# A decoder trunk's first stage: X turned after the first modulation column, weight units split between the chunks of X, router weights loaded later

## The diff under test

X gets a semaphore of its own (`x_in`), and TensorE waits for it and for one modulation column before it turns X; the second column is waited for ahead of chunk 6, whose bank holds it. The gate biases and the router weights are loaded behind the six weight units that fill the ring, and the router's rounding and rest come behind the eight chunks. ScalarE and VectorE process one of the first four weight units behind every second chunk of X in layer 0.

```diff
@@ -1402,15 +1402,15 @@
 
             for m in range(2 * DC):
                 mod_load_first(sp, m)
-            sp.dma_start(X[:, :, :], x_d).then_inc(x_load, 16)
+            sp.dma_start(X[:, :, :], x_d).then_inc(sem("x_in"), 16)
+            for s in range(RING):
+
+                m = max(m for m in range(2 * DC) if m % RING == s)
+                sp.wait_ge(modw_used, m + 1)
+                load(sp, s, 0, w_in[0, :, 2 * (s % 4):2 * (s % 4) + 2, 512 * (s // 4):512 * (s // 4) + 512], 2, 512)
             for l in range(NL):
                 sp.dma_start(BF[:, l, :], a["b_fgate"][l:l + 1, :].to_broadcast([P, HEADS])).then_inc(x_load, 16)
             sp.dma_start(RW[:, :, :], a["router_w"][0].rearrange("(k p) e -> p k e", p=P)).then_inc(x_load, 16)
-            for s in range(RING):
-
-                m = max(m for m in range(2 * DC) if m % RING == s)
-                sp.wait_ge(modw_used, m + 1)
-                load(sp, s, 0, w_in[0, :, 2 * (s % 4):2 * (s % 4) + 2, 512 * (s // 4):512 * (s // 4) + 512], 2, 512)
             for l in range(NL):
                 b = BASE[l]
                 for c in range(5):
@@ -1554,8 +1554,6 @@
             act.copy(VCOL[:, :], PS[:, 0, DC:32]).then_inc(vcol, 1)
             act.wait_ge(vrow_t, 2)
             act.copy(NCOL[:, :], PS[:, 1, 0:64]).then_inc(vcol, 1)
-            act.wait_ge(x_load, 16 * 4)
-            act.copy(RWH[:, :, :], RW[:, :, :]).then_inc(sem("router_rounded"), 1)
             for l in range(NL):
                 b = BASE[l]
                 if l:
@@ -1569,6 +1567,11 @@
                 for k in range(DC):
                     te_scale(act, TE["h1", l] + k, 0, k, T, *((NMC[:, 1, j, k:k + 1] for j in range(2)) if l else
                                                           (scale_col(0, 0, k), shift_col(0, 0, k))))
+                    if l == 0 and k % 2:
+                        round_unit(act, b + k // 2, 0)
+                if l == 0:
+                    act.wait_ge(x_load, 16 * 3)
+                    act.copy(RWH[:, :, :], RW[:, :, :]).then_inc(sem("router_rounded"), 1)
 
                 def z_take(c):
                     for i in range(TC):
@@ -1596,7 +1599,7 @@
                         ins.then_inc(z_out, 1)
                 for c in range(5):
                     for u in range(4):
-                        if l == 0 or c:
+                        if c:
                             round_unit(act, b + 4 * c + u, 0, 2 * win_cols(c))
                     if c:
                         z_take(c - 1)
@@ -1724,19 +1727,22 @@
             mod_sum(dv, 1)
             mod_take(dv, 0, 4)
             mod_take(dv, 1, 6)
-            dv.wait_ge(sem("router_rounded"), 1)
-            dv.tensor_tensor(RWL[:, :, :], RW[:, :, :], RWH[:, :, :].bitcast(fp32), SUB).then_inc(sem("router_split"), 1)
             for l in range(NL):
                 b = BASE[l]
                 if l:
                     ln_dve(dv, 1, None, lambda i: dv.wait_ge(sem("ffn_t"), i + 1))
                 for k in range(DC):
                     te_split(dv, TE["h1", l] + k, 0, k, T)
+                    if l == 0 and k % 2:
+                        rest_unit(dv, b + k // 2, 0)
                 if l:
                     affine(dv, 1, TE["h1", 1] + 8)
+                else:
+                    dv.wait_ge(sem("router_rounded"), 1)
+                    dv.tensor_tensor(RWL[:, :, :], RW[:, :, :], RWH[:, :, :].bitcast(fp32), SUB).then_inc(sem("router_split"), 1)
                 for c in range(5):
                     for u in range(4):
-                        if l == 0 or c:
+                        if c:
                             rest_unit(dv, b + 4 * c + u, 0, 2 * win_cols(c))
                         for q in MOD_WHEN[l, c]:
                             mod_sum(dv, q, range(2 * u, 2 * u + 2))
@@ -1904,8 +1910,8 @@
             pe.transpose(PS[:, 1, 0:64], NROW[:, :], CST[0:64, C_ID:C_ID + 64]).then_inc(vrow_t, 1)
             mod_reduce(pe, 0, 4)
             mod_reduce(pe, 1, 6)
-            pe.wait_ge(mod_out, 2)
-            pe.wait_ge(x_load, 16 * 4)
+            pe.wait_ge(mod_out, 1)
+            pe.wait_ge(sem("x_in"), 16)
             pe.wait_ge(vcol, 2)
             for l in range(NL):
                 b = BASE[l]
@@ -1921,6 +1927,8 @@
                     turn_x(pe, 1)
                 else:
                     for k in range(DC):
+                        if k == 6:
+                            pe.wait_ge(mod_out, 2)
                         te_transposes(pe, TE["h1", 0] + k, k, [X[:, i, k * P:(k + 1) * P] for i in range(TC)])
                 for c in range(5):
                     n = win_cols(c)
```

More of the change, by code:

```diff
@@ L1404, in _ @@
                 mod_load_first(sp, m)
-            sp.dma_start(X[:, :, :], x_d).then_inc(x_load, 16)
-            for l in range(NL):
-                sp.dma_start(BF[:, l, :], a["b_fgate"][l:l + 1, :].to_broadcast([P, HEADS])).then_inc(x_load, 16)
-            sp.dma_start(RW[:, :, :], a["router_w"][0].rearrange("(k p) e -> p k e", p=P)).then_inc(x_load, 16)
+            sp.dma_start(X[:, :, :], x_d).then_inc(sem("x_in"), 16)
             for s in range(RING):
@@ L1413, in _ @@
                 load(sp, s, 0, w_in[0, :, 2 * (s % 4):2 * (s % 4) + 2, 512 * (s // 4):512 * (s // 4) + 512], 2, 512)
+            for l in range(NL):
+                sp.dma_start(BF[:, l, :], a["b_fgate"][l:l + 1, :].to_broadcast([P, HEADS])).then_inc(x_load, 16)
+            sp.dma_start(RW[:, :, :], a["router_w"][0].rearrange("(k p) e -> p k e", p=P)).then_inc(x_load, 16)
             for l in range(NL):
```

## The computation

```python
    c_act = jax.nn.silu(c)
    for layer in range(DEPTH):
        mod = c_act @ w_mod[layer] + b_mod[layer]
        shift1, scale1, gate1, shift2, scale2, gate2 = [m[:, None, :] for m in jnp.split(mod, 6, axis=-1)]
        h = x * (1.0 + scale1) + shift1
        y = _hybrid_mixer(h, w_in[layer], ...)      # begins with z = h @ w_in
        x = _layer_norm(ALPHA * x + (1.0 + gate1) * y, ln1_g[layer], ln1_b[layer])
        h = x * (1.0 + scale2) + shift2
        ...                                         # dense SwiGLU, or in layer 1 the router and experts
        x = _layer_norm(ALPHA * x + (1.0 + gate2) * y, ln2_g[layer], ln2_b[layer])
```

## Baseline

| | |
|---|---|
| time, median of 3 (lowest, highest) | 2708.17 us (2700.54, 2713.48) |
| the profiled execution: time, span | 2702.74 us, 2700.9 us |
| TensorE matmul busy | 2386.2 us, 88% of the span |
| VectorE, ScalarE, GpSimd busy | 1677.3, 1207.7, 282.0 us |
| mean granted TensorE clock | 0.940 |
| HBM traffic over the span | 192 GB/s |
| load of X: issued at, until landing | 23.39 us, 9.4 us |
| load of the router weights: issued at, until landing | 24.92 us, 11.2 us |

### Its profile

One profiled execution on the slowest core, in us unless ns is written; L12 is line 12 of the kernel. 1 busy time (PEld: TensorE's weight loads), 2 busy tenths in 40 slices (PEclk: granted clock), 3 DMA queues, 4 the chain that ended last, 5 costly groups with the idle time before them and its releaser, 6 DMA issues. The chain is left out here.

```text
span 2700.9 us, 34411 instructions
## 1 busy us (share of the span) xinstructions
PE 2386.2 (88%) x12168; PEld 2037.6 (75%) x12169; DVE 1677.3 (62%) x1901; ACT 1207.7 (45%) x1644; POOL 282.0 (10%) x290
## 2 busy tenths in 40 slices
PE   4988999999979789489999799959999996999991
PEld 4777778888767677368787699948999986878781
DVE  6545677644475455668989745542334345989894
ACT  2235532222232454267778644422222223778782
POOL 1230038400011300100000000000000000000004
PEclk9979999999989799689999899979999997999996
DMA  9627225433245212279999866632333324999993
GB/s 337 216 79 274 77 74 186 138 94 96 73 145 213 65 32 63 98 270 370 359 359 384 310 199 195 195 119 81 106 109 109 93 93 164 371 350 384 353 370 117
DMA packets 231585, 521.30 MB, mean 193 GB/s; under 512 B 18092, under 2 KB 43794, under 8 KB 231440
## 3 DMA queue, kind: packets, MB, share of 16 engines
q1 hardware_dynamic: 211248, 448.47, 48.3%
q0 software_dynamic: 19648, 69.00, 7.4%
q10 hardware_dynamic: 544, 2.10, 0.2%
HBM read 488.05 MB, written 29.36 MB: 192 GB/s over the span
## 5 line engine op out<-in xcount | busy, mean ns | idle before, releaser
L193 DVE TENSOR_TENSOR WL<-RAW,WH 128x1024 fp32r<-128x1024 f32 (+1 forms) x802 | 1001.2, 1267 | 462.6 <-ACT WH L187 434.6
L187 ACT CAST WH<-RAW 128x1024 fp32r<-128x1024 f32 (+1 forms) x802 | 828.9, 1050 | 769.2 <-PE PS L1126 271.2
L1126 PE MATMUL PS<-HTH,WH 128*128 128x224 f32 (+1 forms) x896 | 290.3, 324 | 14.8 <-DVE HTL L226 6.5
L1126 PE MATMUL PS<-HTL,WH 128*128 128x224 f32 (+1 forms) x896 | 289.2, 323 | 0.0
L1126 PE MATMUL PS<-HTH,WL 128*128 128x224 f32 (+1 forms) x896 | 289.2, 323 | 0.0
L966 PE MATMUL PS<-WH,HTH 128*128 128x512 f32 x672 | 268.3, 399 | 18.7 <-PEq L295 12.9
L966 PE MATMUL PS<-WH,HTL 128*128 128x512 f32 x672 | 264.0, 393 | 0.0
L966 PE MATMUL PS<-WL,HTH 128*128 128x512 f32 x672 | 263.4, 392 | 0.0
L1126 PEld LDWEIGHTS PS<-HTH,WH 128*128 128x128 f32 x896 | 172.3, 192 | 24.8 <-issue 17.7
L1126 PEld LDWEIGHTS PS<-HTH,WL 128*128 128x128 f32 x896 | 172.2, 192 | 7.1
L1126 PEld LDWEIGHTS PS<-HTL,WH 128*128 128x128 f32 x896 | 172.1, 192 | 7.1
(11 more groups left out here) (285 smaller groups left out, 4211.1 us busy)
## 6 DMA issues: line engine op xcount, KB each, us to landing
RAW<-in_exp_w_gate SPq DMA_DIRECT2D x224, 512.0 KB, 5.2
RAW<-in_exp_w_up SPq DMA_DIRECT2D x224, 512.0 KB, 5.1
RAW<-in_exp_w_down SPq DMA_DIRECT2D x224, 512.0 KB, 5.1
MODW<-in_w_mod POOLq DMA_DIRECT2D x80, 512.0 KB, 5.7
RAW<-in_w_in SPq DMA_DIRECT2D x32, 512.0 KB, 6.0
expert_rows<-ZERO SPq DMA_DIRECT2D x4, 4096.0 KB, 27.6
RAW<-in_ffn_w_gate SPq DMA_DIRECT2D x22, 512.0 KB, 4.1
RAW<-in_ffn_w_up SPq DMA_DIRECT2D x22, 512.0 KB, 3.7
```

Of the source, the lines that this page charges most:

```text
L187: eng.copy(WH[s][:, 0:n], RAW[s][:, 0:n]).then_inc(rounded, 1)
L193: eng.tensor_tensor(WL[s][:, 0:n], RAW[s][:, 0:n], WH[s][:, 0:n].bitcast(fp32), SUB).then_inc(split, 1)
L1126: ins = eng.matmul(o, wt[s][:, f:f + P], xt[:, k, 0:N], start=(k == 0 and j == 0 and (not small or fc % 2 == 0)), stop=(k == DC - 1 and j ...
```

## Measured

Run time stayed within half a per cent, down by 0.34%.

| | before | after |
|---|---|---|
| time, median of 20 (lowest, highest) | 2706.65 us (2700.54, 2719.15) | 2698.37 us (2692.95, 2707.97) |
| ratio, 95% interval | | 0.9966 (0.9958 to 0.9975) |
| the profiled execution: time, span | 2702.74, 2700.9 us | 2705.19, 2703.4 us |
| mean granted TensorE clock | 0.940 | 0.939 |

The ratio stands for a gain of 9.2 us of 2706.65, with an interval of 6.8 to 11.4 us; the two medians are 8.3 us apart. The two profiled executions stand the other way round: that of after is one of its slower ones, that of before one of its faster ones. So the stage is read first, and the span later.

A forecast was written before the change was run, and what follows sets the result against it. VectorE's eight chunks ahead of the first weight unit were taken to hold the projection's start, then the turn's end; clock and modulation sums cancel. 2708.2 - 7 = 2701 us, range 2693 to 2709.

The forecast's parts named there:

- VectorE holds the start before, the end of TensorE's turn holds it after: Start of the first projection: moves from 47.96 to 41.1 us, 6.9 us sooner, set by the end of the turn.
- The first unit's rest is ready near 40.5, each later one 3.4 us on: VectorE, first weight units: two chunks (2.2 us) plus 1.2 us each, keeping pace with TensorE's 5.4 us or more.
- The turn, all 32 transposes, takes 6.0 us: TensorE's turn of X before the projection: all transposes take 6.0 us, ending at 41.1 us.
- The turn begins 1.1 us sooner: TensorE's turn of X: no wait for second modulation column or router's weights, so it begins some 1.1 us sooner.
- The clock gives back 1 to 2 us: First projection on TensorE: with no idle stretch ahead, it may lose 1 to 2 us less to a low clock.
- the modulation sums take 1 to 2 us: Reduction ending the first four units: sums after the fourth modulation load can hold it 1 to 2 us, cancelling the clock.
- the fourth modulation load: It waits for the last chunk of X, which comes at about 49.5 us with four rests in between; before, 47.33.
- Earlier weight loads crowd out the modulation loads in four column groups: Strongest way to slower: 3 us in each following group, 12 less 7 gained, 2713 us; chance of slower 0.04.
- Loads of the next stages give back a little: Stages behind the projection: work moves forward with it, but some loads there give back a little; no size given.

## Looking back

### Why the prediction was right, and which term it mis-sized

Predicted were 2701 us, with a range of 2693 to 2709; measured were 2698.37 us, and by the ratio a gain of 9.2 us (6.8 to 11.4) where 7 was forecast. The range also holds the time of the kernel before, so what speaks for the prediction is its mechanism, step by step. The main cause of the gain is that VectorE splits the first weight unit behind two chunks of X instead of eight: the projection's first matmul starts at 40.80 instead of 47.96 us. With that part alone the kernel gained as much as with the whole change (ratio 0.9964, interval 0.9949 to 0.9978), and without it nothing (0.9996, 0.9982 to 1.001).

- *VectorE holds the start before, the end of TensorE's turn holds it after.* Right. Forecast were 41.1 for 47.96, 6.9 us; measured 40.80, 7.16 us, with the first rest ready 0.55 us earlier. With 48 unused transposes behind the turn the start moved on by 4.41 us, the reduction behind the first four units by 4.40, and the time by about 3.8 us (the two intervals overlap a little).
- *The first unit's rest is ready near 40.5, each later one 3.4 us on.* Right: ready at 40.25, one each 3.26 us. TensorE never waited for one in these four units.
- *The turn, all 32 transposes, takes 6.0 us.* It took 5.91 us from its start to the first matmul. That it came out so close is in part luck. A transpose took 421 ns at the low clock and 272 ns at the high one, the clock rose somewhere inside each turn, and the turn took 5.08 to 6.20 us in seven profiles. The prediction carried the one turn that it had seen over as a constant.
- *The turn begins 1.1 us sooner, as it waits for neither the second modulation column nor the router's weights.* It began 1.29 us sooner (34.89 for 36.18). Of the two waits, that for the router's weights had held it: before, the second column was done at 35.16 us, and ScalarE, released by the landing of these weights, began to round them at 36.11. But the earlier turn was worth less than it looks. The splitting alone, with the turn where it was, started the projection at 41.67, 0.87 us later than the whole change, and its time was no worse. The earlier turn and the moved loads alone gave nothing: the router weights then landed at 46.3 us and held ScalarE for 2.09 us. In the whole change ScalarE comes to them only at 47.35 us, behind the chunks and the four units, and does not wait.
- *The clock gives back 1 to 2 us, the modulation sums take 1 to 2 us, and I let the two cancel.* This is the term that was mis-sized. The clock gave 1.50 us: the four units took 21.89 us instead of 23.39. The same 21.89 us were measured with the old order of work and TensorE kept busy through the idle stretch, so it is the clock and not the order. The sums took nothing: the fourth modulation load came at 49.46, as forecast (49.5), but the eighth sum was done at 62.54, 0.15 us before the reduction started at 62.69. That is close: with the splitting alone the reduction waited 0.56 us for it. Without this cancelling the sum is 7.16 + 1.50 = 8.66 us, inside the measured interval.
- *Earlier weight loads crowd out the modulation loads in four column groups.* It did not come. No reduction behind a column group waited for a modulation sum. After the first group TensorE waited 2.45 us for the next unit's rest, as before, and 1.39 us at each of the next two, as before.
- *Loads of the next stages give back a little.* In the one pair of profiles GpSimd waited 6.57 us for its shifted copies of ZR behind the projection, 5.79 before; but the same wait lay anywhere from 5.41 to 7.11 us in the seven profiles, so this cannot be put down to the change. VectorE's operations held behind GpSimd took more, and the clock most: it stayed at 0.50 from 200 to 206 us where it had been at 0.89. Near 213 us the lead was 0.3 us in that pair. With the splitting alone the same row came at 208.99 us, 4.65 us sooner than before, and the medians of 20 runs each keep 8.3 us. So the clock's part of the lost lead is scatter between executions; how 4.65 us in one profile go with 8.3 us between the medians was not followed further.

The Trainium skill, "TensorE: Matmul & The Clock Gate", Part 1, says that TensorE's clock is gated to the lower of two levels when the array has been idle, and that the point of the change varies because the gate's own schedule does not start anew with the kernel. The trace agrees: 0.50 behind the 5.79 us idle stretch, 1.00 without it; and with 28 unused transposes, which left TensorE idle for the last 2.53 us, it still fell to 0.58, while with 48, which left 1.47 us, it stayed at 1.00. These are single profiles and give no limit: 2.45 us of idle time behind the first column group lowered the clock in five profiles of seven.

### What to carry to other kernels

Where one engine prepares both operands of a matmul, look at the order in which it makes them ready: a first weight unit that stands behind eight chunks, of which that unit's matmuls need two, makes the waiting engine wait for six chunks too many. Price such a move by the engine that becomes the limit next (here the turn on TensorE), and add the clock that the vanished idle stretch had cost, read from the first matmuls behind it. An engine that becomes the limit brings its own scatter with it, here up to 1.1 us from the moment at which the clock rises inside the turn. A load that is moved back is free only while something else is in front of its user: the same move of the router weights was hidden in the whole change and held ScalarE for 2.09 us without the rest of it.

### What the runs showed of the hardware

A short idle stretch of the same length sometimes lowers TensorE's clock and sometimes does not. Behind the first column group TensorE waits 2.45 us in every kernel here. The clock fell behind it in five profiles of seven. Before the change it stayed at 1.00 behind it (76 to 80 us) and the second group took 25.14 us (75.67 to 100.81); after, it fell to 0.57, and the group took 26.72 us (67.03 to 93.75). The windows after:

```profile
67.00:69.00 2.00, 1.97 (x5) 1.58 (x6) 1.90 (x2) 0.07 (x1) 0.53 (x1) 0.57 0.54 114
69.00:71.00 2.00, 2.00 (x6) 1.57 (x6) 2.00 (x3) 0.00 (x0) 0.53 (x1) 0.58 0.77 255
```

So one profiled pair can hide a gain of this size, and the lead has to be read stage by stage.

A 128x128 transpose of float32 takes 421 ns at the low clock and 272 ns at the high one. In all seven profiles the turn of X began with the first and ended with the second; ahead of it stood 3.6 us of small matmuls and at most 1.44 us of idle time.

A small VectorE operation (KRO, 128x64) takes 0.21 us alone and ten times that when it starts just behind a GpSimd operation. The first of them took 2.25 us in the profiles of the change and of all five experiments. In each it started 0.17 or 0.18 us behind a GpSimd operation of 2.34 or 2.35 us (L1491) and ended with it. In the profile before it took 0.22 us, as it started 2.60 us behind; there the same GpSimd operation had held a VectorE operation on RTK for 2.37 us. The Trainium skill, "SBUF — State Buffer", in "Who interferes with whom", says that a VectorE instruction with two SBUF inputs contends with a GpSimd instruction that reads SBUF, and that whichever comes second is blocked to the end. The traces agree, with 2.25 us for 0.22.
